# Layer 3: the other half's backward sweep moved into layer 2's own-half MLP, MLP norm sums on VectorE

### What is the reference?

```python
def rglru_direction(xc, w_a, b_a, w_x, b_x, lam, h0, reverse):
    r  = sigmoid(blockdiag(xc, w_a) + b_a); ig = sigmoid(blockdiag(xc, w_x) + b_x)
    log_a = (-8 * r) * softplus(-lam);      a = exp(log_a)
    u = sqrt(-expm1(2 * log_a)) * (ig * xc)
    h = scan(h = a * h + u), forward or reversed
def lru_mixer(x, ...):
    gate, rec = split(x @ w_in); xc = depthwise_conv(rec, conv_w) + conv_b   # 4 taps
    y = gelu(gate) * (h_forward + h_backward); return y @ w_out
def trunk(x, cond, h0_all, p):
    for i in range(4):
        sh1, sc1, g1, sh2, sc2, g2 = split(silu(cond) @ w_mod[i] + b_mod[i])
        x = layer_norm(ALPHA * x + g1 * mixer_i(x * (1 + sc1) + sh1))
        x = layer_norm(ALPHA * x + g2 * (square(relu(h @ w1 + b1)) @ w2 + b2)), h = x * (1 + sc2) + sh2
```

### Which lines change?

Pass 1 is taken out of the front of layer 3. Its units stand in slots of the MLP of layer 2, half 0: `TAIL_REC` and `TAIL_BD` say before which unit (0 to 31 `up`, 32 to 39 `down`) TensorE does the `rec` and gate products of a tile, `TAIL_ACT` and `TAIL_DVE` say the same of the other work. Its buffers move into the tiles of half 1 of x, and its narrow copy moves from ScalarE to VectorE. The 48 modulation tiles of layer 3 now all come in the MLP of layer 2, half 1 (27 beside `up`, 21 beside `down`), where 16 came beside `up` of half 0 before. The two small products for the border (`mini_rec`) stand ahead of pass 2. For the three MLP norms of layers 0 to 2 (both halves), z and its squares are added over the 8 tiles in fp32 on VectorE, and TensorE does 4 fp32 matmuls at the end in place of 32 bf16 ones. The tables and functions, cut:

```diff
+
+    SUMMED = (1, 3, 5)
+    S1, S2 = ([f32(H_LO + h * 16384 + i * 4096, HT) for h in range(2)] for i in range(2))
+    ZQ = [[f32(H_LO + h * 16384 + 8192 + i * 4096, HT) for i in range(2)] for h in range(2)]
...
              {0: HID_LO + 16384, 1: HID_LO + 24576},
              [{0: (X_LO, X_LO + 8192), 1: (HID_LO + 32768, HID_LO + 36864)},
               {0: (X_LO + 16384, X_LO + 24576), 1: (HID_LO + 49280, HID_LO + 53376)}]),
-        Pass(3, 1, (1,), {1: (1,)}, L3B + 8192, XB[0], XB[1], {1: L3B + 4096},
-             [{1: (REST + (4 * s + 1) * 4096, REST + (4 * s + 3) * 4096)} for s in range(2)]),
+        Pass(3, 1, (1,), {1: (1,)}, XB[0], XB[0] + 4160, XB[0] + 8256, {1: XB[0] + 10304},
+             [{1: (XB[0] + 14400 + s * 8192, XB[0] + 18496 + s * 8192)} for s in range(2)]),
...
     _long = sorted([k for k in range(1, 26)] + [k for k in range(1, 26, 3)])
     for _l in range(1, DEPTH):
         _n = 0
-        for _ph, _slots in ((('w1', 1), [] if _l == 1 else _w1), (('w2', 1), _down), (('w1', 0), _long if _l == 1 else _w1)):
+        _plan = {1: ([], _down, _long), 2: (_w1, _down, _w1),
+                 3: (sorted(list(range(1, 26)) + [8, 16]), [k // 3 for k in range(21)], [])}[_l]
+        _bufs = {1: ((), (0,), (0, 1, 2)), 2: ((0, 1), (0,), (0, 1)), 3: ((0, 1, 2), (0, 3, 4), ())}[_l]
+        for _ph, _slots, _b in zip((('w1', 1), ('w2', 1), ('w1', 0)), _plan, _bufs):
             for _i, _s in enumerate(_slots):
-                MOD_AT.setdefault((_l, *_ph, _s), []).append((_n, _i % (3 if _l == 1 else 2) if _ph[0] == 'w1' else 0))
+                MOD_AT.setdefault((_l, *_ph, _s), []).append((_n, _b[_i % len(_b)]))
                 _n += 1
...
+    TAIL_REC = {11: 0, 16: 1, 21: 2, 26: 3, 31: 4, 33: 5, 35: 6, 36: 7}
+    TAIL_BD = {14: 0, 19: 1, 24: 2, 29: 3, 33: 4, 34: 5, 36: 6, 37: 7}
+    TAIL_ACT = {31: (('copy', 4),), 32: (('root', 3),), 33: (('tanh', 4), ('copy', 5), ('decay', 4)),
+                34: (('root', 4), ('tanh', 5), ('decay', 5)), 35: (('copy', 6), ('root', 5)),
+                36: (('tanh', 6), ('copy', 7), ('decay', 6)), 37: (('root', 6), ('tanh', 7), ('decay', 7)),
+                38: (('root', 7),)}
+    TAIL_DVE = {32: (('conv_a', 4), ('conv_b', 4), ('scan', 3)),
+                33: (('drive', 4), ('conv_a', 5), ('guard', 4), ('conv_b', 5)),
+                34: (('scan', 4), ('drive', 5), ('guard', 5)), 35: (('conv_a', 6), ('scan', 5), ('conv_b', 6)),
+                36: (('drive', 6), ('conv_a', 7), ('guard', 6), ('conv_b', 7)),
+                37: (('scan', 6), ('drive', 7), ('guard', 7)), 38: (('scan', 7),)}
+    for _c in range(4):
+        for _d, _what in ((0, 'copy'), (3, 'tanh'), (4, 'decay')) + (((6, 'root'),) if _c < 3 else ()):
+            TAIL_ACT[11 + 5 * _c + _d] = TAIL_ACT.get(11 + 5 * _c + _d, ()) + ((_what, _c),)
+        for _d, _what in ((1, 'conv_a'), (2, 'conv_b'), (4, 'drive'), (5, 'guard')) + (((8, 'scan'),) if _c < 3 else ()):
+            TAIL_DVE[11 + 5 * _c + _d] = TAIL_DVE.get(11 + 5 * _c + _d, ()) + ((_what, _c),)
 
...
     ring_plan += [('sc', c) for c in range(C)] + [('k8', 'sc_w_out', 0, c) for c in (0, 512)]
     mlp_groups(1)
     ring_plan += [('pool', 0)]
-    mlp_groups(2)
-    ring_plan += [('bd', 1)] + w_in(1, 1024, 1536, 1024, 0, 1536, 512) + [('k8', 'lru_w_out', 1, c) for c in (0, 512)]
+    ring_plan.extend(('k8', 'mlp_w1', 2, q * 512) for q in range(8))
+    ring_plan.extend(('w2', 2, mo) for mo in range(C))
+    ring_plan.extend(('k8', 'mlp_w1', 2, q * 512) for q in range(3))
+    ring_plan += w_in(1, 1024)
+    ring_plan.extend(('k8', 'mlp_w1', 2, q * 512) for q in range(3, 8))
+    ring_plan += w_in(1, 1536)
+    ring_plan.extend(('w2', 2, mo) for mo in range(C))
+    REST_WEIGHTS_LATE = len(ring_plan) - 16
+    ring_plan += [('bd', 1)] + w_in(1, 1536, 1024, 0, 1536, 512) + [('k8', 'lru_w_out', 1, c) for c in (0, 512)]
     mlp_groups(3)
...
 
+        def stats_of_sums(ln, h):
+            e.wait_ge(*summed.at((ln, h)))
+            claim(2, (mean, (ln, h)))
+            claim(3, (var, (ln, h, 0)))
+            for p, src in ((2, S1[h]), (3, S2[h])):
+                for b in (slice(0, 512), slice(512, 1024)):
+                    ins = e.matmul(PS[p][:, b], lhsT=ONESF, rhs=src[:, b], start=True, stop=True)
+            ins.then_inc(*mm.up(('st', ln, h, 7)))
+
         def flush():
             if pending:
-                stats(*pending.pop())
+                ln, h, mo = pending.pop()
+                if ln in SUMMED:
+                    stats_of_sums(ln, h)
+                else:
+                    stats(ln, h, mo)
 
...
-                narrow[0] = 1
+                if mo == 0 or 2 * l + 1 not in SUMMED:
+                    narrow[0] = 1
                 unit(('down', l, h, mo), [R[:, k * P:(k + 1) * P] for k in range(NJ)], HID, (z, (2 * l + 1, h, mo)),
                      [hid.at((l, h, k)) for k in range(NJ)])
                 flush()
-                pending.append((2 * l + 1, h, mo))
+                if mo == 7 or 2 * l + 1 not in SUMMED:
+                    pending.append((2 * l + 1, h, mo))
                 give(g, ('down', l, h, mo))
 
         def mlp(l):
             for h in HALVES[l]:
-                up(l, h)
-                down(l, h)
+                tail = tail_units if l == 2 and h == 0 else lambda at: None
+                up(l, h, tail)
+                down(l, h, tail)
             if l == DEPTH - 1 or kinds[l + 1] == 2:
                 flush()
...
+        def tail_units(at):
+            if at in TAIL_BD:
+                c = TAIL_BD[at]
+                e.wait_ge(*bd_in.at(1))
+                for t in (1, 0):
+                    unit(('bd', 1, 2 + t, c, 1), [BDW[:, (t * 8 + c) * P:(t * 8 + c + 1) * P]], [PASS[1].XCB],
+                         (gate, (1, 2 + t, c, 1)), [xcbt.at(c)])
+            if at in TAIL_REC:
+                c = TAIL_REC[at]
+                if c % 4 == 0:
+                    tail_w[0] = take('k8', 'lru_w_in')
+                recs(1, c, tail_w[0])
+                if c % 4 == 3:
+                    give(tail_w[0], ('rec', 1, c, 0))
 
         def sconv(l):
...
             elif l == 3:
-                gb = lru_tail()
-                lru_both(2, gb, lambda: mini_blocks(gb))
+                gb = take('bd')
+                gm = take('k8', 'lru_w_in')
+                narrow[0] = 1
+                mini_rec(1, gm, flush)
+                give(gm, ('mini', 1))
+                lru_both(2, gb, lambda: mini_blocks(gb), lambda g: mini_rec(0, g))
             out_proj(l)
...
+            if ln in SUMMED:
+                if mo >= 2:
+                    e.wait_ge(*summed.at((ln, h, mo - 2)))
+                e.activation(out=ZQ[h][mo % 2], in_=xa, func=AF.Square).then_inc(*zsq.up((ln, h, mo)))
+                return
             if mo >= 4:
...
             lnB = norm(2 * l + 1, 1)
+            if l == 2:
+                return with_tail(lnB)
             up(l, 0, None, lnB)
             for mo in range(C):
                 squares(2 * l + 1, 0, mo)
                 steps(lnB, 2)
             run_out(lnB)
             return norm(2 * l + 1, 0)
+
+        def tail_steps(at):
+            for what, c in TAIL_ACT.get(at, ()):
+                {'copy': rec_out, 'tanh': gate_tanh, 'decay': decays, 'root': roots}[what](1, c)
+
+        def with_tail(lnB):
+            for j in range(NJ):
+                tail_steps(j)
+                e.wait_ge(*mm.at(('up', 2, 0, j)))
+                e.activation(out=HID[j], in_=PS[bank['up', 2, 0, j]], func=AF.Relu,
+                             bias=V('b1', 64 + j)).then_inc(*relu.up((2, 0, j)))
+                steps(lnB, 1 if j == 0 else 2 if 6 <= j <= 9 else 0)
+            run_out(lnB)
+            for mo in range(C):
+                tail_steps(NJ + mo)
+                squares(5, 0, mo)
+            return norm(5, 0)
 
         def rest():
...
                                    op0=ALU.mult, op1=ALU.add).then_inc(*z.up((ln, h, mo)))
+            if ln in SUMMED and mo:
+                sum_z(ln, h, mo)
+                if mo > 1:
+                    sum_squares(ln, h, mo - 1)
+                if mo == 7:
+                    sum_squares(ln, h, 7)
+
+        def sum_z(ln, h, mo):
+            e.wait_ge(*z.at((ln, h, mo)))
+            if mo > 1:
+                e.wait_ge(*summed.at((ln, h, 'z', mo - 1)))
+            e.tensor_tensor(out=S1[h], in0=X[h][0] if mo == 1 else S1[h], in1=X[h][mo],
+                            op=ALU.add).then_inc(*summed.up((ln, h, 'z', mo)))
+
+        def sum_squares(ln, h, mo):
+            e.wait_ge(*zsq.at((ln, h, mo)))
+            if mo > 1:
+                e.wait_ge(*summed.at((ln, h, mo - 1)))
+            e.tensor_tensor(out=S2[h], in0=ZQ[h][0] if mo == 1 else S2[h], in1=ZQ[h][mo % 2],
+                            op=ALU.add).then_inc(*summed.up((ln, h, mo)))
+            if mo == 1:
+                summed.same((ln, h, 0), (ln, h, 1))
+            if mo == 7:
```

(118 more changed lines are left out.)

### What did one profiled run look like?

One profiled execution on the slowest core, in us unless ns is written; L12 is line 12 of the kernel. 1 busy time (PEld: TensorE's weight loads), 2 busy tenths in 40 slices (PEclk: granted clock), 3 DMA queues, 4 the chain that ended last, 5 costly groups with the idle time before them and its releaser, 6 DMA issues.

```text
span 3043.0 us, 28477 instructions; the slowest of 8 cores (3020.3 to 3043.0 us)
## 1 busy us (share of the span) xinstructions
PE 2319.8 (76%) x10083; PEld 1016.4 (33%) x10288; DVE 1579.7 (52%) x1838; ACT 1302.1 (43%) x1194; POOL 75.9 (2%) x147
## 2 busy tenths in 40 slices
PE   1645468998979998999999414999999334547995
PEld 0222123443434443444444101444444111212442
DVE  5789776542630664732541587622620676874213
ACT  2768656523322423641322325621321556765312
POOL 0000000000000000000000000000000000000000
PEclk9777679999989999999999756999999677778997
DMA  9431665655854221455653201655643010122432
GB/s 269 138 90 69 166 171 122 149 104 131 201 145 76 49 50 42 106 144 140 151 138 70 42 0 28 159 123 145 175 79 70 12 28 1 28 42 47 79 70 70
DMA packets 63594, 298.11 MB, mean 98 GB/s; under 512 B 7008, under 2 KB 7136, under 8 KB 45408
## 3 DMA queue, kind: packets, MB, share of 16 engines
q0 software_dynamic: 20592, 148.42, 27.2%
q1 hardware_dynamic: 42864, 147.87, 14.1%
HBM read 423.63 MB, written 21.04 MB: 146 GB/s over the span
## 4 chain that ended last, share of the span: by engine, by line
PE 56%; DVE 14%; ACT 11%; issue 10%; DMA 7%; SPq 2%; DVEq 0%; ACTq 0%; POOLq 0%
PE ps L519 54%; DMA arena<-wmodT 6%; PE ps L531 2%; DVE arena L1365 2%; DVE arena L1211 2%; ACT arena L794 1%; SPq L1816 1%; DVE arena L1614 1%; DVE arena L1217 1%; DVE arena L1111 1%; DVE arena L1196 1%; ACT arena L1001 1%; SPq L1740 1%; ACT arena L962 1%; DMA arena<-wstream 1%
## 5 line engine op out<-in xcount | busy, mean ns | idle before, releaser
L519 PE MATMUL ps<-arena 128*128 128x512 bf16 x9561 | 2222.9, 391 | 543.8 <-ACT arena L962 279.2
L519 PEld LDWEIGHTS ps<-arena 128*128 128x128 bf16 x9760 | 970.6, 100 | 1780.4 <-issue 701.8
L771 ACT ACTIVATE arena<-arena 128x1024 bf16<-128x1024 f32 x112 | 118.1, 1055 | 835.9 <-DVE arena L1196 835.9
L1196 DVE SCALAR_TENSOR_TENSOR arena<-ps,arena 128x1024 f32<-128x1024 f32 x112 | 143.4, 1283 | 599.4 <-PE ps L519 583.8
L1111 DVE SCALAR_TENSOR_TENSOR arena<-arena 128x1024 f32<-128x1024 f32 x192 | 232.7, 1221 | 276.0 <-DMA arena<-wmodT 275.5
L833 ACT ACTIVATE arena<-ps,arena 128x1024 bf16<-128x1024 f32 x192 | 212.9, 1111 | 343.0 <-PE ps L519 307.2
L1238 DVE TENSOR_TENSOR arena<-arena 128x1024 bf16<-128x1024 bf16 x192 | 132.1, 691 | 284.7 <-ACT arena L833 284.5
L531 PE MATMUL ps<-arena 128*128 128x512 bf16 x442 | 124.5, 406 | 140.7 <-ACT arena L772 133.1
L1365 DVE SCALAR_TENSOR_TENSOR arena<-arena 128x1024 f32<-128x1024 f32 (+1 forms) x96 | 157.3, 1639 | 8.1
L1735 POOL DMA_DIRECT2D arena<-wstream x139 | 73.4, 529 | 2874.8 <-PE ps L519 2643.1
L806 ACT ACTIVATE arena<-arena 128x1024 f32<-128x1024 f32 x104 | 125.5, 1230 | 16.0 <-DVE arena L1217 16.0
(11 more groups left out here) (141 smaller groups left out, 1032.3 us busy)
## 6 DMA issues: line engine op xcount, KB each, us to landing
arena<-wstream POOLq DMA_DIRECT2D x139, 1024.0 KB, 8.8
arena<-wmodT SPq DMA_DIRECT2D x176, 512.0 KB, 6.6
arena<-wmodT SPq DMA_DIRECT2D x4, 2048.0 KB, 40.8
arena<-xT SPq DMA_DIRECT2D x16, 512.0 KB, 21.4
xsp<-arena SPq DMA_DIRECT2D x8, 512.0 KB, 20.1
xcsp<-arena SPq DMA_DIRECT2D x8, 512.0 KB, 2.6
hfsp<-arena SPq DMA_DIRECT2D x8, 512.0 KB, 2.7
arena<-xcsp SPq DMA_DIRECT2D x8, 512.0 KB, 10.1
```

The lines of the kernel that those rows point to most:

```text
L519: ins = e.matmul(PS[p][:, b], lhsT=ws[i], rhs=xs[i][:, b], start=(i == 0), stop=(i == n - 1))
L771: e.activation(out=zb_of(ln, h, mo), in_=xa, func=AF.Copy)
L1196: e.scalar_tensor_tensor(out=xa, in0=PS[bank[key]], scalar=der(l, 'z1s' if first else 'z2s', mo), in1=xa, op0=ALU.mult, op1=ALU.add).then_ ...
```

### How long did it take before?

| | |
|---|---|
| median of the runs | 3040.62 us |
| profiled execution, its own time | 3044.34 us |
| profiled execution, span of the slowest core | 3043.0 us (others 3020.3 to 3038.7) |
| granted TensorE clock, mean of each core | 0.887 to 0.894 |
| PE busy | 2319.8 us, 76% |
| DVE (VectorE) busy | 1579.7 us, 52% |
| ACT (ScalarE) busy | 1302.1 us, 43% |
| chain that ended last, share by engine | PE 56%, DVE 14%, ACT 11%, issue 10%, DMA 7% |

### What was predicted before the run?

The prediction took layer 2's MLP as bound by TensorE and the backward sweep by the chain between engines; 3040.6 - 130 + 35 + 12 - 9 gave about 2949 us, between 2908 and 2990.

### What happened to the run time?

Faster: a run takes 2.4% less time than it did.

The changed kernel takes 2967.27 us (median of 4 runs, 2959.65 to 2977.86) against 3044.91 us (median of 4 runs) before: ratio 0.9758, 95% interval 0.9734 to 0.9782. It is about 2.4% faster. The range of the prediction (2908 to 2990 us) holds the time, its centre (2949 us) was 18 us too low.

A forecast was written before the change was run, and what follows sets the result against it.

The forecast's parts named there:

- The sweep's stage leaves the path and a bare norm takes its place: Front of layer 3: 176 us from layer 2's last z_add to pass 2 shrink to some 46, removing 130 us.
- 160 matmuls of the sweep at 0.217 us: Layer 2's MLP, half 0: the backward sweep's matmuls of 128x512 run where PE is full, giving back 35 us.
- 12 us of TensorE stops: Layer 2's MLP, half 0: gate products wait for a convolution placed only one slot earlier; 12 us allowed for PE stalls.
- The modulation tiles move at no cost: Layer 2's MLPs: modulation tiles move from one PE-bound MLP to another, costing nothing.
- The norm sums gain 9 us: Six MLP norms: four fp32 matmuls (3.5 us) replace 32 statistics matmuls (9 us); 1.5 us gained each, 9 us.
- The strongest way to a slower kernel: Crowded slots: late DVE stops PE for a tile's 17.0 us chain eight times, 3073 us; chance of slower 0.03.

### Why was the prediction right, and where its sizes were off?

The main cause of the 2.4% is the move of the backward sweep over half 1 from the front of layer 3 into layer 2's own-half MLP. At the front of layer 3 it ran as a chain between engines, 17.0 us for each of 8 tiles, with TensorE busy for 40% of the time. There it cost 138.2 us (404.4 us before, 266.2 after, medians of the cores), and between the units of a TensorE-bound MLP it costs 55.4 us (229.0 to 284.4). The rest of the span, by the medians of its parts, moved by 0.1 us. With the norm sums alone, and the sweep where it was, the kernel stayed within noise of the kernel before (ratio 0.9993, 0.9968 to 1.0019); with the sweep moved alone it took 0.9820 of it.

- *The sweep's stage leaves the path and a bare norm takes its place: 130 us off.* Right; 138.2 us measured. From the last z_add to pass 2 it is 42.7 us where 46 was forecast, and the first tile of pass 2 (layer 3's recurrence over the core's own half) is 3.5 us quicker than before (20.6 us to the next convolution, 24.1 before).
- *160 matmuls of the sweep at 0.217 us cost 35 us where TensorE is full.* Right in kind: with 112 of them left out the MLP was 18.2 us shorter, and 24.3 us is 112 x 0.217; 3.0 us of the difference went into a longer stop and 1.8 us into slow matmuls behind it.
- *12 us of TensorE stops, as gate products stand one slot behind their convolution.* The cause was right and the size too small: this is one of the steps that missed. In this MLP TensorE idled 16.4 us more than before, 14.4 us of its waits were for the narrow convolution output, and another 6.7 us went into matmuls at the lower clock behind the stops. With the gate products of three tiles one slot later the MLP took 12.5 us less and the kernel took 0.9699 of the time before.
- *The modulation tiles move at no cost.* A small miss: about 3 us. Layer 2's half-1 MLP, which takes them all, is 230.6 us in the changed kernel and 227.2 in the kernel with the norm sums alone; without the sums it is 235.4 us with the tiles moved and 232.5 in the kernel before. On the slowest core of the changed kernel TensorE waited there for ScalarE's relu in 7 stops, 4.8 us in all, where a core of the kernel with the sums alone had one of 0.9 us. That the tiles cause it is inferred: no run moves them alone, and the order of the weight loads changed with them.
- *The norm sums gain 9 us, 1.5 us in each of six norms.* This is the step that failed, in size and in what the sums are for. It priced a statistics matmul at 0.28 us, the mean over all norms, exposed ones included; between `down` units it takes 0.217 us, so that 28 fewer bring 6.1 us, and not 9 for the 32. Up to the end of layer 2's half-1 MLP, behind four of the six norms and the `down` units of the fifth, the span grew by 1.7 us. Its parts say more. Between the end of layer 0 and that point the cores took 1127.5 to 1130.3 us before and 1126.6 to 1128.0 with the sums alone: medians 1129.6 and 1126.7, 2.9 us less, of which the next two parts take back 0.9 us. In an exposed norm, one with no other work beside it, the time from the start of the last z_add to the first subtraction rose from 9.6 to 15.9 us, as much as 28 saved matmuls bring (28 x 0.217 = 6.1 us). What the sums do bring was not in the prediction: with no statistics to hold them, two of the four pairs of PSUM banks into which TensorE writes its units are free for the sweep. With the sums undone and the sweep moved, the MLP took 316.8 us instead of 284.4; with the sums kept but all units between and in its `down` slots held to two pairs, it took 314.3 us. The two pairs are thus worth about 30 us here, and neither half of the change is worth by itself what it is worth with the other.
- *The strongest way to a slower kernel was a VectorE late in the crowded `down` slots, 3073 us.* It did not come: those slots had a single wait of 0.7 us. The stops stood in the `up` slots, by the slot table and not by VectorE's load (170.19 us busy in 286.2).

Of the 18 us between 2949 and 2967, the stage of the sweep and the MLP account for none: 8 us more removed and 8 us more given back (55 against 47) cancel. The median core's span fell by 80.8 us where 92 was forecast: 9 of these 11 us are the forecast gain of the sums, which together with the 3 us of the modulation tiles came to nothing, and 2 are what the medians of the parts leave. About 5 us more is the slowest core, which is what is timed: in the profiled runs it stood 14.7 us above the median core before and 19.5 after. That makes 16; the last 2 lie within the spread of the executions. The 5 us are not shown to belong to the change: this excess was 4.7 to 16.0 us in nine other executions of the kernel before. In the changed kernel's profile some 15 of the 19.5 us arise in one place. Late in layer 1's half-1 MLP the slowest core's VectorE waited 7.0 to 11.5 us at a time for loads of modulation tiles, and another core's 5.2 to 6.6 us. The z_adds behind these waits came late (that part took 238.4 us against a median of 226.8, and the next 233.1 against 229.9), and TensorE waited 15.7 us for the last sum (line waited for: us in all, times, longest), where three other cores waited 2.2 or 2.3 us:

```profile
PE ps L574 <- DVE arena L1290: 15.7, 1, 15.7
```

What an exposed norm pays for its sums is seen behind layer 1, changed kernel, DVE and then PE (the 8 f32 records are 4 matmuls):

```profile
1700.89 1.28 DVE L1270 SCALAR_TENSOR_TENSOR arena<-ps,arena 128x1024 f32<-128x1024 f32 x1 [9.99 <-PE ps L553]
...
1703.49 2.55 DVE L1290 TENSOR_TENSOR arena<-arena 128x1024 f32<-128x1024 f32 x2
...
1716.77 2.35 DVE L1309 TENSOR_TENSOR arena<-arena 128x1024 f32<-128x1024 f32 x2
```

```profile
1706.40 6.22 PE L574 MATMUL ps<-arena 128*128 128x512 f32 x8 [5.69 <-DVE arena L1290]
```

Open is what the sums do in the kernel's time where no sweep runs: the stages behind layer 0 are about 2 us shorter with them, but layer 0's own-half MLP varies by 11 us between the cores of one execution, and the interval of the run with the sums alone is about 15 us wide.

### What carries over to other kernels?

A stage bound by a chain between engines can be laid between the units of a stage bound by TensorE; it then costs its own matmuls, a stop wherever a product stands too few slots behind what feeds it, and, behind each stop of over 3 us here, time at the lower clock, so the slot table is worth checking stop by stop in the timeline. Count PSUM buffers as you count engine time: a change that only frees PSUM for most of a stage can be worth nothing that is measured where it stands alone and 30 us of a stage for what is put beside it. And sums taken off TensorE lengthened the tail of an exposed norm by what they saved, so they pay where other work covers that tail. A VectorE that stands waiting for a load holds up all behind it: look at the slowest core as well as at the median.

### What did the runs show of the hardware?

Stops of 3.3 us cost TensorE more than their length. Windows of the changed kernel around the stop at 2189 us, the four columns of use being window, length, PE busy and the granted clock (third from the end):

```profile
2185.00:2189.00 4.00, 4.00 (x21) 1.76 (x18) 3.77 (x4) 1.11 (x1) 0.00 (x0) 1.00 0.94 160
2189.00:2192.60 3.60, 0.37 (x2) 0.00 (x0) 3.39 (x5) 1.11 (x1) 0.00 (x0) 1.00 0.55 114
2192.60:2196.20 3.60, 3.54 (x9) 1.34 (x10) 0.52 (x1) 2.55 (x3) 0.00 (x0) 0.53 0.02 5
2196.20:2200.00 3.80, 3.80 (x19) 1.71 (x18) 0.00 (x0) 1.93 (x3) 0.00 (x0) 1.00 0.00 0
```

Behind a stop of 3.3 us the clock stood at half (1.2 of 2.4 GHz): 9 matmuls started in 3.6 us, and 19 in 3.8 us at full clock. Behind stops of 0.63 us, in the run with the gate products one slot later, the next 100 matmuls took 21.74 us, all at full speed. The Trainium skill, page "TensorE: Matmul & The Clock Gate", section "Wait — 56ns, not 53.3ns?", gives 426.7 ns from start to start for 512 columns at 1.2 GHz and 215.7 ns at 2.4 GHz; the trace agrees, with 427 and 216 ns.

An fp32 matmul of 128x512 is two records in the trace, 427 ns each at full clock and 853 ns at half, so 0.85 us at full clock, 4 times a bf16 one. The Trainium skill, page "FP8 and Floating Point Precision", section "TensorE Precision Notes", gives four passes for true FP32, and the trace agrees. TensorE had stood and waited for the sums (2.24 us in the MLP, 5.69 us in an exposed norm), and in both places the first of these records start 853 ns apart, at half clock: the four matmuls took 5.4 and 6.2 us and not the 3.5 us that were estimated.
